# Two output blocks of an encoder trunk: the router's input moved from the normalised rows to the residual, its copy to ScalarE, the projections cut into eight parts

## The diff under test

The transposes read the residual x itself and not the normalised rows; g_ffn is multiplied into the router's weights once for each layer (`fold`), from a turned copy of g_ffn that is a new small input, and 1/rms is multiplied onto the logits in `softmax`. ScalarE, not VectorE, copies the turned tile out of PSUM. Normalising still writes the rows that the mixture gathers, but is placed later. Each tile's projection is cut into eight parts instead of four and the other TensorE work is placed anew between them; in layer 0 the projection has a second pair of banks. The order of VectorE's work around the selection rounds changes too.

```diff
@@ setup
+        gain_T = s.sb("gain_T", [P, KD])
...
-        oT_ps = s.psum("oT", [P, 2, 4, P])
-        y_ps = s.psum("y", [P, 2, SAMPLE])
+        oT_ps = s.psum("oT", [P, 2, 4, P]) if layer == 1 else None
+        YS = 2 if layer == 0 else 1
+        y_ps = s.psum("y", [P, YS, 2, SAMPLE])
@@ SyncE
+                    sp.wait_ge(xT_done, i - 1)
...
+            sp.dma_start(gain_T[:, :], io.g_ffn_T[layer]).then_inc(small_landed, 16)
@@ ScalarE
+            def copy_xT(i):
+                act.wait_ge(xT_done, i + 1)
+                wait(act, router_done, i)
+                act.activation(xnT[:, :, :], xT_ps[:, :, :, :].rearrange("p b k n -> p (b k) n"),
+                               ACT.Copy).then_inc(xT_copied, 1)
...
             for i in range(TILES):
                 if i:
                     square(i - 1)
+                    copy_xT(i - 1)
                 if i + 1 < TILES:
                     copy_oT(i + 1)
                 if i == LAST_SAMPLE + 1:
                     exp(0)
             square(TILES - 1)
+            copy_xT(TILES - 1)
             exp(1)
@@ VectorE
-            def copy_xT(i):
...
+            def fold():
+
+                dve.wait_ge(small_landed, 48)
+                dve.tensor_tensor(w_r[:, :, :], w_r[:, :, :], gain_T[:, :].unsqueeze(2).to_broadcast([P, KD, EXPERTS]),
+                                  ALU.mult).then_inc(w_folded, 1)
...
-                dve.wait_ge(router_done, SAMPLE_TILES if part == 0 else TILES)
-                dve.tensor_copy(logits[:, at, :], logits_ps[part]).then_inc(logits_ready, 1)
+                done = SAMPLE_TILES if part == 0 else TILES
+                dve.wait_ge(router_done, done)
+                dve.wait_ge(rstd_ready, done)
+                dve.tensor_tensor(logits[:, at, :], logits_ps[part],
+                                  rstd[:, done - count:done].unsqueeze(2).to_broadcast([P, count, EXPERTS]),
+                                  ALU.mult).then_inc(logits_ready, 1)
...
+            fold()
             for i in range(LAST_SAMPLE + 2):
                 if i:
                     add(i - 1)
-                    normalise(i - 1)
                 low_oT(i + 1)
                 if i:
-                    copy_xT(i - 1)
+                    normalise(i - 1)
             softmax(0)
             softmax_end(0)
             add(LAST_SAMPLE + 1)
-            normalise(LAST_SAMPLE + 1)
             copy_aff(0)
 
 
-            BEFORE = [1, 3, 4, 5, 6, 6] if layer == 0 else [2, 5, 6, 7, 7, 7]
+            ADD = 6 if layer == 0 else 8
             for r in range(ROUNDS[0] + 1):
-                if r == BEFORE[0]:
-                    copy_xT(TILES - 2)
-                if r == BEFORE[1]:
+                if r == 1:
+                    normalise(TILES - 2)
+                if r == ADD:
                     add(TILES - 1)
-                if r == BEFORE[2]:
-                    normalise(TILES - 1)
-                if r == BEFORE[3]:
-                    copy_xT(TILES - 1)
-                if r == BEFORE[4]:
-                    softmax(1)
                 if r < ROUNDS[0]:
                     choose(0, r)
-                if r == BEFORE[5]:
-                    softmax_end(1)
+            softmax(1)
+            normalise(TILES - 1)
+            softmax_end(1)
             list_choices(0)
             copy_aff(1)
@@ TensorE
-                        wait(pe, x_ready, 2 * i - 1 + n)
-                    for k in range(part * KO // 4, (part + 1) * KO // 4):
+                        wait(pe, x_ready, 2 * (i - YS) + 1 + n)
+                    for k in range(part * KO // 8, (part + 1) * KO // 8):
...
             def turn_x(i):
-                pe.wait_ge(xn_ready, i + 1)
+                pe.wait_ge(x_ready, 2 * i + 2)
                 wait(pe, xT_copied, i)
                 for k in range(KD):
-                    last = pe.transpose(xT_ps[:, k // 4, k % 4, :], xn[:, i % 2, k * P:(k + 1) * P], ident)
+                    last = pe.transpose(xT_ps[:, k // 4, k % 4, :], x[:, i % 2, k * P:(k + 1) * P], ident)
...
             for i in range(TILES):
                 project(i, 0)
-                if i == LAST_SAMPLE + 2:
-                    turn_aff(0)
+                if i:
+                    turn_x(i - 1)
                 project(i, 1)
+                project(i, 2)
+                if i and i != LAST_SAMPLE + 2:
+                    route(i - 1)
+                project(i, 3)
                 if i + 1 < TILES:
                     turn_o(i + 1)
-                if i:
-                    turn_x(i - 1)
-                project(i, 2)
-                if i:
+                project(i, 4)
+                project(i, 5)
+                if i == LAST_SAMPLE + 2:
                     route(i - 1)
-                project(i, 3)
+                project(i, 6)
+                if i == LAST_SAMPLE + 1:
+                    turn_aff(0)
+                project(i, 7)
             turn_x(TILES - 1)
             route(TILES - 1)
             turn_aff(1)
```

More of the change, by code:

```diff
@@ L1376, in output_block @@
         oT_done, oT_high, oT_split, y_done = s.sem("oT_done"), s.sem("oT_high"), s.sem("oT_split"), s.sem("y_done")
-        w_used = s.sem("w_used")
+        w_used, w_folded = s.sem("w_used"), s.sem("w_folded")
         x_ready, x_stored = s.sem("x_ready"), [s.sem("x_stored0"), s.sem("x_stored1")]
@@ L1539, in add @@
                     dve.wait_ge(y_done, 2 * i + n + 1)
-                    dve.tensor_tensor(x[:, slot, cols], x[:, slot, cols], y_ps[:, n, :],
+                    dve.tensor_tensor(x[:, slot, cols], x[:, slot, cols], y_ps[:, i % YS, n, :],
                                       ALU.add).then_inc(x_ready, 1)
@@ L1546, in normalise @@
                 dve.wait_ge(rstd_ready, i + 1)
-                if i == 0:
-                    dve.wait_ge(small_landed, 32)
                 if i >= 2:
-                    dve.wait_ge(xT_done, i - 1)
                     dve.wait_ge(xn_stored[slot], 16 * (i // 2))
@@ L1553, in normalise @@
                                          in1=gain[:, :], op0=ALU.mult, op1=ALU.mult).then_inc(xn_ready, 1)
-            def copy_xT(i):
-                dve.wait_ge(xT_done, i + 1)
-                wait(dve, router_done, i)
-                dve.tensor_copy(xnT[:, :, :], xT_ps[:, :, :, :].rearrange("p b k n -> p (b k) n")).then_inc(xT_copied, 1)
+            def fold():
+                dve.wait_ge(small_landed, 48)
+                dve.tensor_tensor(w_r[:, :, :], w_r[:, :, :], gain_T[:, :].unsqueeze(2).to_broadcast([P, KD, EXPERTS]),
+                                  ALU.mult).then_inc(w_folded, 1)
             def softmax(part):
                 at, count, step = TILES_OF[part], COUNT_OF[part], 4 * part
-                dve.wait_ge(router_done, SAMPLE_TILES if part == 0 else TILES)
-                dve.tensor_copy(logits[:, at, :], logits_ps[part]).then_inc(logits_ready, 1)
+                done = SAMPLE_TILES if part == 0 else TILES
[4 more added lines that the diff above has]
+                                  ALU.mult).then_inc(logits_ready, 1)
                 dve.wait_ge(logits_ready, part + 1)
@@ L1669, in project @@
                 for n in range(2):
-                    cols = slice(n * SAMPLE, (n + 1) * SAMPLE)
+                    cols, out = slice(n * SAMPLE, (n + 1) * SAMPLE), y_ps[:, i % YS, n, :]
                     if part == 0:
-                        wait(pe, x_ready, 2 * i - 1 + n)
-                    for k in range(part * KO // 4, (part + 1) * KO // 4):
+                        wait(pe, x_ready, 2 * (i - YS) + 1 + n)
+                    for k in range(part * KO // 8, (part + 1) * KO // 8):
                         if i == 0:
@@ L1676, in project @@
                         high, low = oT_hi[:, i % 2, k, :], oT_lo[:, i % 2, k, :]
[L1677 to L1680, removed]
+                        pe.matmul(out, high, w_hi(k)[:, cols], start=(k == 0), stop=False)
+                        pe.matmul(out, high, w_lo[:, k, cols], start=False, stop=False)
+                        last = pe.matmul(out, low, w_hi(k)[:, cols], start=False, stop=(k == KO - 1))
+                    if part == 7:
                         last.then_inc(y_done, 1)
-                    if i == TILES - 1 and n == 1 and part < 3:
+                    if i == TILES - 1 and n == 1 and part in (1, 3, 5):
                         last.then_inc(w_used, 1)
             def turn_x(i):
-                pe.wait_ge(xn_ready, i + 1)
+                pe.wait_ge(x_ready, 2 * i + 2)
                 wait(pe, xT_copied, i)
                 for k in range(KD):
-                    last = pe.transpose(xT_ps[:, k // 4, k % 4, :], xn[:, i % 2, k * P:(k + 1) * P], ident)
+                    last = pe.transpose(xT_ps[:, k // 4, k % 4, :], x[:, i % 2, k * P:(k + 1) * P], ident)
                 last.then_inc(xT_done, 1)
@@ L1694, in route @@
                 if i == 0:
-                    pe.wait_ge(small_landed, 32)
+                    pe.wait_ge(w_folded, 1)
```

(2 more changed lines are left out.)

## The computation

```python
# two layers; layer 0 has latent attention, layer 1 grouped attention
o = attention(...)                     # (n, 1024) in layer 0, (n, 2048) in layer 1
x = x + o @ w_o                        # output block: projection and residual
h = x * rsqrt(mean(x * x) + 1e-6) * g_ffn[i]
# expert choice on h, for the prompt (256 tokens) and the sample (512 tokens) apart
aff = softmax(h @ w_r, axis=-1)        # 16 experts
gate, idx = top_k(aff.T, cap)          # cap = 32 (prompt), 64 (sample) tokens of each expert
xe = h[idx]
hid = silu(xe @ w_g) * (xe @ w_u)
x = x + scatter_add((hid @ w_d) * gate)
```

## Where the time went without the edit

| what | value |
|---|---|
| median of 3 runs | 2360.64 us |
| profiled execution | 2362.12 us, its span 2360.3 us |
| TensorE busy | 2164.9 us (92%) |
| VectorE busy | 1592.0 us (67%) |
| ScalarE busy | 1298.6 us (55%) |
| TensorE idle at the end of block 0 (333 to 450 us) | 4.2 for the normalised tile, 1.3 for its copy, 3.4 for the prompt's softmax, 8.4 for the lists |
| the same in block 1 (1545 to 1770 us) | 4.2, 1.3, 3.4 and 6.7 us |
| one selection round of the sample, VectorE | 2.27 us from start to start |
| eight transposes, then sixteen router matmuls, on TensorE | 1.04 and 1.85 us in the midst of the projections, 1.97 and 3.60 us after the last |
| a tile's PSUM copy of 128x1024 by VectorE, by ScalarE | 1.22 us, 1.02 us |
| store of a normalised tile, issue to landing | 2.6 least, 3.0 median, 12.2 most |

### Profiler output for the unedited kernel

One profiled execution on the slowest core, in us unless ns is written; L12 is line 12 of the kernel. 1 busy time (PEld: TensorE's weight loads), 2 busy tenths in 40 slices (PEclk: granted clock), 3 DMA queues, 4 the chain that ended last, 5 costly groups with the idle time before them and its releaser, 6 DMA issues. The chain is left out here.

```text
span 2360.3 us, 31768 instructions
## 1 busy us (share of the span) xinstructions
PE 2164.9 (92%) x10660; PEld 1643.5 (70%) x10660; DVE 1592.0 (67%) x1712; ACT 1298.6 (55%) x1582; POOL 648.7 (27%) x550
## 2 busy tenths in 40 slices
PE   8899979599999999958999999979959999999993
PEld 4688868477777777636888888857747777777772
DVE  3466663888888888835556665542268888888883
ACT  3477751277777777733343443331117777777772
POOL 1255520023244234134222222100002234234322
PEclk9999989799999999979999999989979999999996
DMA  7000006699999999632111110432179999999973
GB/s 269 1 1 1 0 29 224 232 375 383 389 385 380 395 380 382 239 112 81 50 50 50 49 49 14 156 121 84 66 288 361 396 384 381 392 383 381 388 282 129
DMA packets 162393, 514.09 MB, mean 218 GB/s; under 512 B 11584, under 2 KB 43072, under 8 KB 162048
## 3 DMA queue, kind: packets, MB, share of 16 engines
q1 hardware_dynamic: 155136, 487.75, 54.6%
q0 software_dynamic: 7168, 25.17, 4.6%
HBM read 478.28 MB, written 34.60 MB: 217 GB/s over the span
## 5 line engine op out<-in xcount | busy, mean ns | idle before, releaser
L1931 DVE TENSOR_TENSOR m_w_lo<-s_raw,m_w_hi 128x2048 fp32r<-128x2048 f32 x384 | 865.9, 2288 | 144.1 <-ACT m_w_hi L1880 142.6
L1880 ACT ACTIVATE m_w_hi<-s_raw 128x2048 fp32r<-128x2048 f32 x384 | 731.1, 1916 | 175.5 <-PE m_ps_down L1976 77.3
L1851 POOL DMA_INDIRECT acc<-m_ye,m_row_scatter x32 | 47.0, 1470 | 688.2 <-ACT m_ye L1897 688.2
L1974 PE MATMUL m_ps_gate<-m_w_hi,m_xeT_hi 128*96 128x512 f32 x512 | 205.8, 402 | 3.8 <-DVE m_xeT_lo L1937 3.8
L1974 PE MATMUL m_ps_down<-m_w_hi,m_hidT_hi 128*96 128x512 f32 x512 | 203.9, 398 | 3.8 <-DVE m_hidT_lo L1937 3.8
L1976 PE MATMUL m_ps_gate<-m_w_hi,m_xeT_lo 128*96 128x512 f32 x512 | 204.0, 398 | 0.0
L1976 PE MATMUL m_ps_down<-m_w_hi,m_hidT_lo 128*96 128x512 f32 x512 | 203.9, 398 | 0.0
L1974 PE MATMUL m_ps_up<-m_w_hi,m_xeT_hi 128*96 128x512 f32 x512 | 203.8, 398 | 0.0
L1976 PE MATMUL m_ps_up<-m_w_hi,m_xeT_lo 128*96 128x512 f32 x512 | 202.6, 396 | 0.0
L1975 PE MATMUL m_ps_down<-m_w_lo,m_hidT_hi 128*96 128x512 f32 x512 | 202.3, 395 | 0.0
L1975 PE MATMUL m_ps_gate<-m_w_lo,m_xeT_hi 128*96 128x512 f32 x512 | 202.3, 395 | 0.0
(11 more groups left out here) (232 smaller groups left out, 4307.5 us busy)
## 6 DMA issues: line engine op xcount, KB each, us to landing
s_raw<-in_w_gate SPq DMA_DIRECT2D x128, 1024.0 KB, 7.7
s_raw<-in_w_up SPq DMA_DIRECT2D x128, 1024.0 KB, 7.3
s_raw<-in_w_down SPq DMA_DIRECT2D x128, 1024.0 KB, 8.0
s_raw<-in_w_qkv_b SPq DMA_DIRECT2D x16, 512.0 KB, 5.7
s_raw<-in_w_qkv_b SPq DMA_DIRECT2D x32, 256.0 KB, 6.0
s_raw<-in_w_o_b SPq DMA_DIRECT2D x1, 8192.0 KB, 23.7
acc<-o_x SPq DMA_DIRECT2D x12, 512.0 KB, 2.6
xn<-o_xn SPq DMA_DIRECT2D x12, 512.0 KB, 3.0
```

Source lines behind the costliest of these rows:

```text
L1851: pool.indirect_dma_start(out=io.acc, out_offset=bass.IndirectOffsetOnAxis(ap=row_scatter[:, :], axis=0), in_=ye[:, :], in_offset=None, co ...
L1880: act.activation(hi[:, split, :, :].rearrange("p k n -> p (k n)"), raw[:, slot, :], ACT.Copy).then_inc(hi_ready, 1)
L1931: dve.tensor_tensor(lo[:, split, :, :].rearrange("p k n -> p (k n)"), raw[:, slot, :], hi[:, split, :, :].rearrange("p k n -> p (k n)"), A ...
L1974: pe.matmul(out[:, cols], left_hi[:, k, :], hi[:, split, kk, cols], start=(k == 0), stop=False)
```

## Forecast, written ahead of the run

TensorE was taken to bound both output blocks up to the last projection, so only the tail from last add to the prompt's affinities could move: 2360.6 - 5.4 (block 1) - 2.8 (block 0) = 2352.4 us, range 2348.5 to 2357.0.

## Timing with the edit

New time over old: 0.9974, so close to no change.

The changed kernel takes 2353.69 us (median of 8 runs, 2351.75 to 2355.32) against 2360.42 us (8 runs, 2357.21 to 2362.04) of the kernel before; the ratio is 0.9974, with a 95% interval of 0.9964 to 0.9984. It is 6.7 us faster. The profiled execution took 2353.68 us, with a span of 2351.9 us (before 2362.12 and 2360.3).

What follows compares the result with a forecast made beforehand.

Steps and rivals of the forecast that it cites:

- TensorE's work up to the last projection would not change: Both output blocks: TensorE bounds them up to the last projection, and the change takes nothing from it there.
- turning the residual shortens the tail only together with the rest: Block 1: transposes start about 1731.5, not 1734.95; ScalarE squares and copies, so the router starts about 1733.9, not 1738.24.
- Block 1's chain was put at 5.4 us saved: Block 1, after the last add: the copy of the prompt's affinities comes at about 1740.5 instead of 1745.87.
- the router, taken at the low clock with 3.60 us: Block 1's tail: the router starts at about 1733.9 and, at the slow 3.60 us, ends by 1737.5.
- the gain would pass on whole: Behind both blocks: the 5.4 and 2.8 us saved should reach the total time undiminished.
- have landed by then: Start of the mixtures: their first weights have already landed, so they do not hold back the gain.
- its strongest counter-case: Both blocks' ends: the last normalised tile's later store, landing in 12.2 us, outlasts the lists; about 2359.7 us, no change.
- Block 0 was put at 2.8 us: Block 0's end: the copy of the prompt's affinities comes at about 437.8 instead of 440.57.
- The sample's selection started 3.0 us earlier counted from the block's start (2.6 forecast): Block 0: the copy of the sample's affinities starts at about 411.0, 2.6 us earlier.
- VectorE's idle time ahead of the last softmax: Block 0: transposes, copy and router end at 434.7 after the last add near 427.9, with VectorE idle for 2 us.
- That VectorE was full before, from the sample's copy to the prompt's: Block 0 of the kernel before: VectorE is full from 413.62 to 440.57.
- The eight parts and the earlier sample selection were given a role in block 1's chain: Block 1: VectorE has done all eight rounds by 1727, because the sample's affinities come some 4.6 us earlier.

## Review

### Why the prediction was right, and where its steps were not

The prediction said 2352.4 us, faster by 8.2 us: 5.4 from block 1 and 2.8 from block 0. The time is 2353.69 us, 6.7 us less than before, inside the range of 2348.5 to 2357.0; by the traces block 1 gave 4.5 us and block 0 3.4 us, 8.0 together.

The main cause of the gain is the chain behind the last projection: add, transposes, copy, router, softmax, selection. In block 1 it shrank from 22.26 to 15.13 us between the last add and the last list, while the projections ahead of it kept their length (190.87 and 190.56 us). Of these 7.1 us, 3.5 are the transposes that no longer wait for square, 1/rms and normalise, 1.1 the transposes and the copy behind them, 1.6 the router, and 1.0 the softmax without a selection round in it. In block 0 the whole block shrank from 114.71 to 111.29 us.

- **That TensorE's work up to the last projection would not change** held. In block 1 the same two numbers show it, and TensorE was busy for 169.2 and 169.1 us of them; in block 0 it was busy for 82.7 and 82.8 us up to the last add.
- **That turning the residual shortens the tail only together with the rest** was implied, and the runs bear it out. With the residual turned in the kernel before and nothing else, TensorE's transposes ran 3.5 us earlier and then waited 5.66 us for VectorE's copy: the kernel took 2360.10 us, as before. With the new order and ScalarE's copies but the normalised rows turned, block 0 saved 0.8 us and block 1, from the last add to the mixture, 2.0. Both together save 3.4 and 4.2 on the same count. This rests on the rows of the blocks, from one trace of each kernel; the time of the kernel with the normalised rows, 2354.60 us, is only 0.9 us above the changed kernel's, with overlapping intervals, and in its trace the stretches outside the blocks came out 4.0 us shorter. The reason for that is open.
- **Block 1's chain was put at 5.4 us saved and measured 7.1 to 7.4.** The 7.1 us are counted from the last add to the last list, the 7.4 from the block's start to the prompt's affinities. The mis-sized term is the router, taken at the low clock with 3.60 us; it took 1.96. TensorE now idles 0.78 us and then 1.11 us after its projections, instead of 4.25 and 1.31 us, and the granted clock in its transposes and its router was 1.00, the higher of its two levels (1.2 and 2.4 GHz), instead of 0.50: 1.09 and 1.96 us instead of 1.97 and 3.60. For the router this was in part luck: in two variants with the same short waits it took 2.72 and 3.41 us. The Trainium skill, page TensorE: Matmul & The Clock Gate, section Part 1: The HAM clock gate, tells of an idle state at 1.2 GHz and a busy one at 2.4 GHz; the trace agrees for the long wait, as the transposes behind 4.25 us of idling ran at 0.50 and those behind 0.78 us at 1.00.
- **That the gain would pass on whole failed in block 1.** The step was that the mixture's first weights "have landed by then"; they had not. When the lists were ready, at 1743.1 us, the DMA engines were still moving 430 GB/s (from 1743 to 1744 us), and 12 GB/s only from 1745 us on. The last tile's two stores are queued behind 12 MB of them and landed about 18.0 us after the last add's start, where the lists were ready after 15.13 us, so the block ended 3.99 us behind its lists instead of 1.09. In the kernel before, they had landed 5.9 us ahead of the last list; the chain got 7.1 us shorter, and the stores landed 1.6 us later behind the last add. With the last four of the loads issued behind the stores the gap was 1.09 us again, though the time fell by 1.4 us only (2352.27 us), within the overlap of the intervals. The prediction had this mechanism as its strongest counter-case (a landing of 12.2 us in both blocks, 2359.7 us); it struck in one block, with a landing of about 11 us, and cost 2.9 us, as the lists also came sooner than thought. In block 0 it did not strike: the last store landed about 5.8 us ahead of the last list.
- **Block 0 was put at 2.8 us and measured 3.4.** The sample's selection started 3.0 us earlier counted from the block's start (2.6 forecast). VectorE's idle time ahead of the last softmax was forecast at 2 us and is 2.32 us. That VectorE was full before, from the sample's copy to the prompt's, was not quite so: it had waits of 0.26, 0.65 and 1.53 us there. With the copies put back on VectorE block 0 took 1.14 us more and block 1's chain 0.20 us: the relief of VectorE counts where VectorE is nearly full.
- **The eight parts and the earlier sample selection were given a role in block 1's chain, and have none.** With TensorE's former order of four parts the chain took 15.89 us and block 0 110.65 us, as short as with eight but for 0.8 us in which the router ran at a lower clock. What the former order did cost was a later start of the weights, since SyncE's queue waited for the fifth tile's normalise, which the change had moved behind the copy of the sample's affinities: the gap between the lists and the mixture rose to 7.30 us and the kernel took 2357.10 us, ratio 0.9985 (0.9975 to 0.9994). With that one normalise ahead of the copy again, the loads started 5.0 us sooner, the gap was 1.08 us and the kernel took 2350.44 us, ratio 0.9955 (0.9939 to 0.9972), with four parts.

Two errors in block 1, 2.0 us too little in the chain and 2.9 us too much passed on, nearly cancelled, and block 0 gave 0.6 us more than forecast. That the total came so close to its forecast is in part luck.

### What to carry to other kernels

Taking a step out of a chain paid here only where the next step's engine was free to follow: look at what stands ahead of the consumer in its own program order, here a normalise and a selection round. When a tail gets shorter, a transfer issued long before may be the next thing that ends it. Note how far ahead of the end the last stores land (here 5.9 us, less than the 7.1 us that the chain gave up), and issue stores ahead of bulk loads where you can. And before you move an instruction that its own engine has time for, look at which queue waits for it in order: one normalise placed later held back 12 MB of weights.

### What the runs showed of the hardware that was not expected

- The stores of 0.5 MB landed with the drain of the loads ahead of them, 36.2 to 36.9 us after the first load's issue in six kernels (37.5 us with VectorE's copies), whether the last store was issued 8 or 14 us before they landed. In the Trainium skill, page DMA: Bandwidth & Descriptors, section Queues, rings and completion order, descriptors are consumed in ring order on each of the 16 engines. The trace agrees: the stores that were queued behind the loads landed at about the same distance from the first load in all seven.
- The same sixteen router matmuls behind the same short waits of 0.78 and 1.11 us took 1.96 us in two kernels and 2.72 and 3.41 us in two others, at mean granted clocks of 1.00, 0.68 and 0.53: the moment at which the clock falls behind the projections differed between these traces, by up to 1.5 us on the path. Each kernel has one trace, so whether the kernel or the run decides it isn't shown.
- Code that is the same in all kernels differed from trace to trace by 2.4 to 2.8 us in each of three long stretches, and the projections of block 1 by 2.9 us (189.69 to 192.62) in three kernels with the same program on TensorE. So a cause of 1 to 3 us is read here from the distance between two near rows of one block, and not from the total of a profile.
